# Interleaving the next head's Q/K projection with the current head's attention, one step to one step

### What is the reference?

```python
h = rms_norm(x, norm1_g[l])
z = h @ w_in[l]
(cb, cc, cv, fq, fk, fv, xq, ga, gb, gc, ff) = split_cols(z)
fq = rms_norm(fq.reshape(b, s, 8, 128), fox_q_g[l])     # 8 heads of 128, s = 2048
fk = rms_norm(fk.reshape(b, s, 8, 128), fox_k_g[l])
# forgetting_attention, per head and block of queries:
logits = (q @ k.T) * scale + cb[..., None] - c[:, :, None, :]   # c: cumulated log forget gates
p = softmax(where(q_pos >= k_pos, logits, -inf))
y_fox = p @ v
# two other branches (a gated convolution, a cross-attention), gates, merge, FFN follow
```

### What does the change do?

The fox loop no longer runs the units of a head and then its attention. The units of head 0 run first, as before; after that each block of the attention of head h is followed by one step of the units of head h+1, whose units are cut into five steps (four matmuls; four matmuls; Square; the matmul with ones; Ln, Exp and the product on VectorE), so that 40 steps meet 40 blocks. The second half of a unit is no longer shifted behind the matmuls of the next one. The units get one PSUM bank (bank 6) in place of three, and the attention's sums p times ones get one (bank 5) in place of two. The k and q weights of heads 4 to 7 are issued one head earlier, during the units of head 3, if two weight buffers are free.

```diff
-        fox_rings = (ringS, ringO, ringL)
+        fox_rings = (ringS, ringO, Ring(bk[5:6]))
...
+        fox_w_next = {}
+
+        def fox_prefetch_next():
+            if not fox_w_next and wnfree() >= 2:
+                fox_w_next["k"] = wload(w_in[:, OFF_FK + 512:OFF_FK + 1024])
+                fox_w_next["q"] = wload(w_in[:, OFF_FQ + 512:OFF_FQ + 1024])
+
+        def fox_weights_for(h):
+            if h == 4:
+                for w_ in fox_w.values():
+                    wfree(w_)
+                if fox_w_next:
+                    fox_w["k"], fox_w["q"] = fox_w_next["k"], fox_w_next["q"]
+                    fox_w_next.clear()
...
+        def gen_fox_units_staged(c, h):
+            hv = c.H.fm()
+            rP, rQ = Ring(bk[6:7]), Ring([(bank_tr32, tr_b)])
+            fox_weights_for(h)
+            if h == 3:
+                fox_prefetch_next()
...
+            for T in range(4):
+                for which in (0, 1):
+                    wb, wbb = (wk_c, wq_c)[which]
+                    pbk, pbb = rP.get()
+                    pairs = [(wb[:, kc, hl * 128:(hl + 1) * 128], hv[:, kc, T * 512:(T + 1) * 512]) for kc in range(KC)]
+                    mm(pbk[:], pairs[0:4], [pbb], [wbb] + hT_T(c, T), start=True, stop=False)
+                    yield
+                    mm(pbk[:], pairs[4:8], [pbb], [wbb], start=False, stop=True)
+                    yield
+                    sq, sqb = sqring.get()
+                    act(sq[:], pbk[:], AF.Square, [sqb], [pbb])
+                    yield
+                    qb_, qbb = rQ.get()
+                    mm(qb_[:], [(ones_bf[:], sq[:])], [qbb], [sqb, const_b])
+                    yield
+                    t1, t1b = tring.get()
+                    act(t1[:], qb_[:], AF.Ln, [t1b], [qbb], scale=1.0 / 128, bias=EPS)
+                    act(t1[:], t1[:], AF.Exp, [t1b], [t1b], scale=-0.5)
...
+                    DVE.do(lambda e, dst=dst, pbk=pbk, gcol=gcol, t1=t1: e.scalar_tensor_tensor(
+                        out=dst, in0=pbk[:], scalar=gcol, in1=t1[:], op0=ALU.mult, op1=ALU.mult),
+                        outs=[dstb], ins=[pbb, t1b, cols_b])
+                    yield
...
+            run(gen_fox_units(c, 0))
             for h in range(8):
-                run(gen_fox_units(c, h))
-                run(gen_fox_attn(c, h))
+                interleave(gen_fox_attn(c, h), gen_fox_units_staged(c, h + 1) if h < 7 else None, every=1)
```

More of the change, by code:

```diff
@@ L625, in fox_start @@
             cd["y"] = {(f, T): Buf(init=retire([cd["y"][(f, T)]]) + y_init) for f in range(KC) for T in range(4)}
+        fox_w_next = {}
[10 more added lines that the diff above has]
+                    fox_w_next.clear()
+                else:
+                    fox_w["k"] = wload(w_in[:, OFF_FK + 512:OFF_FK + 1024])
+                    fox_w["q"] = wload(w_in[:, OFF_FQ + 512:OFF_FQ + 1024])
@@ new lines, in gen_fox_units_staged @@
+        def gen_fox_units_staged(c, h):
[4 more added lines that the diff above has]
+                fox_prefetch_next()
+            wk_c, wq_c = fox_w["k"][0:2], fox_w["q"][0:2]
+            set_ = h % 2
+            kslot, qslot = 2 * set_, 2 * set_ + 1
+            kT = CD[:, kslot * 2048:(kslot + 1) * 2048]
+            qT = CD[:, qslot * 2048:(qslot + 1) * 2048]
+            hl = h % 4
+            for T in range(4):
[16 more added lines that the diff above has]
+                    act(t1[:], t1[:], AF.Exp, [t1b], [t1b], scale=-0.5)
+                    dst = (kT, qT)[which][:, T * 512:(T + 1) * 512]
+                    dstb = cd["kq"][((kslot, qslot)[which], T)]
+                    gcol = col(33) if which == 0 else col(32)
+                    DVE.do(lambda e, dst=dst, pbk=pbk, gcol=gcol, t1=t1: e.scalar_tensor_tensor(
+                        out=dst, in0=pbk[:], scalar=gcol, in1=t1[:], op0=ALU.mult, op1=ALU.mult),
+                        outs=[dstb], ins=[pbb, t1b, cols_b])
+                    yield
+            if h == 7:
+                for w_ in fox_w.values():
+                    wfree(w_)
+                fox_w.clear()
```

### What did one profiled run look like?

How to read it: one execution, slowest core, us unless ns; L and a number is a source line. 1 busy time by engine, 2 the same in 40 slices (tenths; PEclk the granted TensorE clock), 3 DMA queues, 4 the chain that set the end, 5 groups by cost and what they waited for, 6 DMA issues and landing times.

```text
span 3400.3 us, 44169 instructions; the slowest of 8 cores (3364.5 to 3400.3 us)
## 1 busy us (share of the span) xinstructions
PE 3113.3 (92%) x15106; PEld 1418.9 (42%) x15106; DVE 1269.0 (37%) x1664; ACT 1291.0 (38%) x2194; POOL 158.6 (5%) x189
## 2 busy tenths in 40 slices
PE   2888889999988989989998888899999899999999
PEld 1443334444433444434443333444444344444444
DVE  1355543266433442212214445524653334321111
ACT  2578775311154153314205777741112523310110
POOL 1000000110000000000000000001000000000000
PEclk6999999999999999999999999999999999999999
DMA  9401002653120185575571010135313024655645
GB/s 118 98 1 26 1 7 38 71 54 50 25 38 13 23 250 99 109 165 100 104 144 26 1 25 1 26 66 53 50 26 50 13 32 112 157 82 122 117 72 127
DMA packets 213337, 228.74 MB, mean 67 GB/s; under 512 B 57992, under 2 KB 183072, under 8 KB 213120
## 3 DMA queue, kind: packets, MB, share of 16 engines
q0 software_dynamic: 179280, 136.71, 30.0%
q1 hardware_dynamic: 33840, 89.21, 7.9%
HBM read 328.68 MB, written 33.55 MB: 107 GB/s over the span
## 4 chain that ended last, share of the span: by engine, by line
PE 79%; ACT 6%; DMA 6%; DVE 5%; issue 3%; another core or an unknown queue 1%; ACTq 0%; DVEq 0%; SPq 0%; POOL 0%; POOLq 0%
PE bank L324 67%; ACT tmp L329 4%; PE bank L713 4%; PE bank L716 3%; PE bank L691 3%; DMA xt<-x 3%; DVE CD L665 2%; DMA w<-w_ffn_out 1%; ACT sq L329 1%; DMA w<-w_in 1%; ACT pb L329 1%; DVE tmp L723 1%; PE bank_tr L324 1%; PE bank_tr L366 1%
## 5 line engine op out<-in xcount | busy, mean ns | idle before, releaser
L324 PE MATMUL bank<-A,w 128*128 128x512 bf16 x3712 | 838.6, 381 | 31.7 <-DVE CD L665 23.2
L324 PE MATMUL bank<-B,w 128*128 128x512 bf16 x3712 | 836.0, 381 | 24.6 <-DVE CD L665 21.6
L329 ACT ACTIVATE tmp<-bank 128x512 f32<-128x512 f32 (+1 forms) x474 | 281.0, 593 | 1271.6 <-PE bank L324 1243.7
L324 PEld LDWEIGHTS bank<-A,w 128*128 128x128 bf16 x3712 | 361.1, 98 | 475.1 <-issue 57.5
L324 PEld LDWEIGHTS bank<-B,w 128*128 128x128 bf16 x3712 | 361.5, 98 | 471.1 <-issue 49.6
L329 ACT ACTIVATE pb<-bank,bias_all 128x512 bf16<-128x512 f32 (+3 forms) x640 | 376.7, 624 | 53.7 <-PE bank L694 23.3
L324 PE MATMUL bank<-CD,w 128*128 128x512 bf16 (+1 forms) x1664 | 377.0, 371 | 0.8 <-DMA w<-w_mem_kv 0.8
L324 PE MATMUL bank<-w,CD 128*128 128x512 bf16 x1472 | 326.3, 384 | 13.1 <-DMA w<-w_ffn_out 13.1
L1014 DVE TENSOR_TENSOR CD<-bank,tmp 128x512 bf16<-128x512 f32 x176 | 121.7, 692 | 471.7 <-PE bank L324 411.6
L691 PE MATMUL bank<-CD 128*128 128x512 bf16 (+3 forms) x640 | 231.2, 367 | 34.2 <-DVE CD L665 34.2
L324 PEld LDWEIGHTS bank<-CD,w 128*128 128x128 bf16 x1664 | 162.7, 98 | 185.4 <-issue 1.2
(11 more groups left out here) (103 smaller groups left out, 2147.3 us busy)
## 6 DMA issues: line engine op xcount, KB each, us to landing
w<-w_ffn_in POOLq DMA_DIRECT2D x40, 1024.0 KB, 13.5
xt<-x SPq DMA_DIRECT2D x64, 512.0 KB, 5.8
w<-w_in POOLq DMA_DIRECT2D x28, 1024.0 KB, 13.2
out<-xt SPq DMA_DIRECT2D x32, 512.0 KB, 4.2
w<-w_ffn_out POOLq DMA_DIRECT2D x16, 1024.0 KB, 12.0
xt<-out SPq DMA_DIRECT2D x64, 256.0 KB, 4.0
out<-xt SPq DMA_DIRECT2D x64, 256.0 KB, 2.5
w<-w_in POOLq DMA_DIRECT2D x48, 256.0 KB, 7.6
```

Source lines behind the costliest of these rows:

```text
L324: fns.append(lambda e, l=l, r=r, i=i: e.matmul(out_ap, lhsT=l, rhs=r, start=(start and i == 0), stop=(stop and i == n - 1)))
L329: return ACT.do(lambda e: e.activation(out=out, in_=in_, func=func, **kw), outs=outs, ins=ins)
```

### How long did it take before?

| quantity | value |
|---|---|
| time, median of 2 runs | 3400.61 us (3397.03 to 3404.19) |
| profiled execution, its time | 3401.83 us |
| its span (slowest core) | 3400.3 us (cores 3364.5 to 3400.3) |
| TensorE (PE) busy | 3113.3 us, 92% |
| ScalarE (ACT) busy | 1291.0 us, 38% |
| VectorE (DVE) busy | 1269.0 us, 37% |
| chain that ended last | PE 79%, ACT 6%, DMA 6%, DVE 5% |

### What happened to the run time?

New time over old: 1.0966, so slower.

The changed kernel takes 3732.01 us (median of all its runs), 1.0966 times the time before (95% interval 1.0930 to 1.1002): it is 9.7% slower, about 330 us. In some executions of every kernel the four cores of one die, or all eight, run at a lower clock and the time is longer, so the ratios compare the other executions only (here 3716.6 with 3389.3 us) and every trace is read on a core whose die kept its clock. The profiled execution has a span of 3714.6 us. The two pages differ above all in the fox stages of the two batch elements. From the page of the kernel after: the busy times, then PE's busy tenths and its granted clock in 40 equal slices.

A forecast was written before the change was run, and what follows sets the result against it. The order on the in-order engines was taken to decide: a head of about 65 us, about 500 us per batch element against 390, so +220 us in all and perhaps 20 for the clock. Forecast 3640 us, 3540 to 3750.

The forecast's parts named there:

- The serial loop: Fox stage: five unit steps and five attention blocks form a chain on in-order engines, 7.1 us, 8 times a head, 57 us.
- The waits on the reciprocal: After blocks 3, 23 and 39, VectorE work of about 4.7 us delays the unit's product; PE waits about 3 us each.
- The clock: Fox stage: gaps lower PE's clock, perhaps 20 us more in all.
- the earlier issue of the weights: Weight prefetch in the fox stage: returns nothing, as no wait of PE for those weights stands there.
- perfect overlap: Fox stage, PE busy 43.35 of 50 us: at most some 6 us a head, about 90 us over 14 heads.
- The way to the other side: Two blocks of lookahead absorb the waits, heads fall to about 42 us, kernel near 3310 us; chance of faster 0.04.

### Why was the prediction right, and which term was too small?

The direction and the mechanism held, and the time lies inside the range, near its upper end: 3640 us were forecast, 3540 to 3750, and 3732 us were measured. The rise was about 240 us by the forecast and is about 330. The main cause of the 330 us is how the next head's projection was laid between the attention's blocks: each of its steps stands one block behind the step that feeds it, on engines that work through their lists in order, and each unit has a single PSUM bank. With a second bank and the later steps moved one to three blocks back, with the same work, the kernel took 0.9957 (0.9929 to 0.9986) times the time before in place of 1.0966. The parts of it, for the 14 heads that overlap:

- The serial loop. The prediction added up matmuls, Square, attention Exp, Ln, Exp and a second attention Exp to 7.1 us, eight times a head, 57 us. With VectorE's reciprocal moved out of the way, which leaves this loop alone, a head took 57.3 us against 48.3 before. That is 14 x 9.0 = 126 us, as forecast. The kernel before itself ran its heads at a granted clock of 0.96 in the mean, and this loop ran at 1.00, so the loop's own cost is somewhat more than these 9.0 us.
- The waits on the reciprocal. The prediction gave about 3 us each, three times a head, for a product that alone frees the unit's bank and stands behind a copy, a 3.35 us reciprocal and a multiplication on VectorE. The trace shows 20 waits of 2.9 us in seven heads. With the clock held up by extra matmuls a head took 66.2 us, so the waits cost 66.2 - 57.3 = 8.9 us a head, 125 us in all, as forecast (111 us by the times of the two kernels, 1.0745 and 1.0418).
- The clock. The prediction gave "perhaps 20 more" for gaps that lower PE's clock; this is the term that was too small. Behind each of those waits PE's granted clock was lower for some 5 us: 0.50 to 0.68, 0.59 in the mean of twenty; at its lower level its matmuls came 0.43 us apart in place of 0.215. Twelve extra matmuls in each gap, 480 in all, raised the clock over these heads from 0.89 to 0.99 and made the kernel 75 us faster than the change is (1.0745 against 1.0966). By the lengths of a head it is 14 x (71.5 - 66.2) = 74 us. The prediction had counted the waits, but not what PE does around them: in the gap read closely it had 1.40 us of work in 4.9.

The three sum to 325 us, of about 330, as they must, because they are differences between the lengths of a head in four kernels; what the runs show is each one's share. Against the 240 us of the forecast 85 are missing. The clock makes up 54 of them; the other 31 are rounding in the forecast's sum: 57 us and three waits of 3 us make a head of 66, it went on with 65, and it took some 49 us for a head before, which is 48.3; so its two main terms came to 220 us, and to 251 as measured. The prediction also said that the earlier issue of the weights returns nothing, since no wait for them stood in the stage; neither trace has one, but the prefetch was not run alone. The forecast that perfect overlap could return at most about 90 us was a bound, and none of these orders came near it: with the steps apart and two banks a head took 46.4 to 47.4 us against 48.3, and the kernel gained 0.4%, some 15 us.

The way to the other side, that the attention's two blocks of lookahead absorb the waits, failed because the lookahead is in PE's list (the logits are ready early), while the Exp that uses them is held in ScalarE's list behind a Square or a Ln that is not ready. The Trainium skill says of this, on the page "PSUM — Partial Sum Buffer", section "Engine vs sequencer instructions", that the queues of ScalarE and VectorE are strict FIFO and that matmuls start in program order; the trace agrees, with ScalarE idle for 2.05 us before a Square and PE for 1.38 us before p times V in one loop.

### What carries over to other kernels?

When work is interleaved on in-order engines, add up the chain from a step round to the same step of the next unit, with what stands ahead of each link in its engine's list, and compare it with the busy time per unit: here 7.3 us against about 5.3 us of PE work (some 42 us a head, eight units). Put as many blocks of the other work between producer and consumer as the chain needs, and give a unit the second bank that this distance takes; here one block was too few, with one bank and with two, and two blocks with two banks were enough; the distance with one bank was not run. A long instruction on a third engine (here a reciprocal of 3.35 us) belongs behind, not ahead of, the short one that frees a buffer.

### What did the runs show of the hardware?

Adding 480 matmuls to gaps of 2.9 us made the kernel 75 us faster. Without them, at one such gap, PE was busy for 1.40 of 4.9 us, its clock fell within that stretch and was 0.51 in the next 5.1 us; with them, busy for 3.99 of 4.9 us, it kept 1.00. Equal gaps did not cost the same: behind twenty of them, all of 2.9 to 3.0 us, the clock was 0.50 to 0.68 in the 5.1 us that followed. Matmuls of 128x512 came 0.43 us apart at the lower level and 0.215 us apart at the higher. The Trainium skill, on the page "TensorE: Matmul & The Clock Gate", section "Back-to-back issue gap", gives N / 1.2 and N / 2.4 + 2.5 ns as the gap of an isolated matmul, by its figures 427 and 216 ns for N = 512; the trace agrees with both, in streams as well, for which the same section gives about 131 ns and the trace does not. With the reciprocal moved out of the way, PE waits twice or three times a loop, 0.4 to 1.6 us each, but is busy for 41.7 of 58 us, and its clock stayed at 1.00: these shorter waits cost no clock.
